# A two-block transformer kernel on one core: the high part of each weight chunk stored with its four channel tiles side by side

**Trace summary.** The page is one execution under the profiler, slowest core; times in us unless marked ns, Lnnn a source line. Parts: engine busy times, 40 slices in busy tenths (PEclk is TensorE's granted clock), DMA queues, the critical chain, the costliest instruction groups (busy, mean ns, idle before and its releaser), DMA issues.

```text
span 2530.4 us, 29267 instructions
## 1 busy us (share of the span) xinstructions
PE 2410.5 (95%) x10750; PEld 1908.9 (75%) x10750; DVE 1356.2 (54%) x2070; ACT 963.0 (38%) x1526; POOL 1116.7 (44%) x554
## 2 busy tenths in 40 slices
PE   4989799999999999889999999998999999999998
PEld 4866577878888878666777888876775668788887
DVE  6889845873533799974566112265566433412222
ACT  3347443331332335754233223335533432422332
POOL 2578512534434639761263444462431014444443
PEclk7999899989999999999999999999997999999999
DMA  6522102525545423220122323322330003233232
GB/s 236 192 83 69 58 26 82 188 92 183 166 153 171 152 73 101 63 73 26 42 83 80 95 91 100 99 76 72 91 84 26 1 26 100 80 95 99 92 99 75
DMA packets 215222, 239.88 MB, mean 95 GB/s; under 512 B 9738, under 2 KB 188746, under 8 KB 215114
## 3 DMA queue, kind: packets, MB, share of 16 engines
q1 hardware_dynamic: 215114, 238.45, 29.9%
HBM read 236.32 MB, written 2.10 MB: 94 GB/s over the span
## 4 chain that ended last, share of the span: by engine, by line
PE 80%; DVE 10%; issue 2%; ACT 1%; POOL 1%; DMA 0%; DVEq 0%; SPq 0%; ACTq 0%; POOLq 0%
PE product L2245 22%; PE product L2246 21%; PE product L2247 21%; DVE side L1668 5%; PE side L2750 2%; PE product L2321 2%; PE side L2548 1%; PE product L2572 1%; PE product L2772 1%; PE side L2760 1%; PE side L2307 1%; PE side L2314 1%; PE side L2341 1%; PE side L2566 1%; PE product L2341 1%
## 5 line engine op out<-in xcount | busy, mean ns | idle before, releaser
L869 POOL TENSOR_TENSOR ring_low<-ring_f,ring_high 128x1024 fp32r<-128x1024 f32 (+1 forms) x350 | 847.3, 2426 | 1260.0 <-ACT ring_high L978 1259.8
L2245 PE MATMUL product<-slot_r,ring_high 128*128 128x512 f32 x2792 | 1107.5, 397 | 43.5 <-ACT slot_f L1162 9.8
L2246 PE MATMUL product<-slot_r,ring_low 128*128 128x512 f32 x2792 | 1094.2, 392 | 0.0
L2247 PE MATMUL product<-slot_r,ring_high 128*128 128x512 f32 x2792 | 1093.9, 392 | 0.0
L2245 PEld LDWEIGHTS product<-slot_r,ring_high 128*128 128x128 f32 x2792 | 529.0, 189 | 173.5 <-issue 32.7
L978 ACT ACTIVATE ring_high<-ring_f 128x1024 fp32r<-128x1024 f32 (+1 forms) x350 | 367.7, 1054 | 704.2 <-DMA ring_f<-in_w_ff 340.9
L2247 PEld LDWEIGHTS product<-slot_r,ring_high 128*128 128x128 f32 x2792 | 528.5, 189 | 112.6
L2246 PEld LDWEIGHTS product<-slot_r,ring_low 128*128 128x128 f32 x2792 | 529.3, 190 | 110.5 <-issue 1.7
L1634 DVE SCALAR_TENSOR_TENSOR va<-product,sqt 128x512 f32<-128x512 f32 x96 | 66.2, 691 | 354.7 <-ACT sqt L1057 353.1
L1668 DVE SCALAR_TENSOR_TENSOR side<-slot_f,cols,side 128x512 f32<-128x512 f32 x332 | 220.6, 744 | 0.0
L1647 DVE TENSOR_TENSOR slot_f<-product,slot_f 128x512 f32<-128x512 f32 x64 | 44.1, 690 | 184.2 <-PE product L2247 184.2
(11 more groups left out here) (282 smaller groups left out, 2201.4 us busy)
## 6 DMA issues: line engine op xcount, KB each, us to landing
ring_f<-in_w_ff SPq DMA_DIRECT2D x128, 512.0 KB, 3.6
slot_f<-in_w_ada SPq DMA_DIRECT2D x48, 1024.0 KB, 6.1
ring_f<-in_w_in SPq DMA_DIRECT2D x96, 512.0 KB, 3.7
ring_f<-in_w_out SPq DMA_DIRECT2D x40, 512.0 KB, 3.5
ring_f<-in_w_up SPq DMA_DIRECT2D x32, 512.0 KB, 3.7
ring_f<-in_w_down SPq DMA_DIRECT2D x32, 512.0 KB, 3.4
slot_f<-in_x SPq DMA_DIRECT2D x4, 512.0 KB, 9.1
ring_f<-in_w_v SPq DMA_DIRECT2D x4, 512.0 KB, 3.8
```

Source lines behind the costliest of these rows:

```text
L869: pool.tensor_tensor(ring_low[:, s, :, 0:n], ring_f[:, s, :, 0:n], ring_high[:, s, :, 0:n].bitcast(F32), ALU.subtract).then_inc(low_ready. ...
L2245: pe.matmul(out_ap, high, rhs_high, start=start, stop=False)
L2246: pe.matmul(out_ap, low, rhs_high, start=False, stop=False)
L2247: return pe.matmul(out_ap, high, rhs_low, start=False, stop=stop)
```

**Timings so far.**

| | before |
|---|---|
| median of three (lowest to highest) | 2536.84 us (2533.47 to 2542.15) |
| profiled execution: its own time | 2532.14 us |
| its span | 2530.4 us |
| mean granted TensorE clock | 0.96 of full speed |
| PE busy (multiplies) | 2410.5 us, 95% |
| PEld busy (weight loads) | 1908.9 us, 75% |
| VectorE (DVE) busy | 1356.2 us, 54% |
| ScalarE (ACT) busy | 963.0 us, 38% |
| GpSimd (POOL) busy | 1116.7 us, 44% |
| multiplies and weight loads of the products (L2245, L2246, L2247) | 2792 of each line; mean 392 to 397 ns and 189 to 190 ns |
| high part on ScalarE (L978) | 350 times, 367.7 us, mean 1054 ns |
| low part on GpSimd (L869) | 350 times, 847.3 us, mean 2426 ns |
| tap additions on GpSimd, 128x512 (L908), two groups | 120 times, mean 1366 and 1460 ns |
| chain that ended last | PE 80% (L2245 22%, L2246 21%, L2247 21%), DVE 10%, issue 2%, ACT 1%, POOL 1% |

**Task.**

```python
def first_block(x, c, w_ada, ...):
    for l in range(DEPTH):                                   # DEPTH = 2
        h = rms_norm(x, g_pre_mix[l]) * (1 + sc_mix) + sh_mix
        y = mixer(h, w_in[l], ..., w_out[l])                 # u = h @ w_in, q/k/v, ..., cat @ w_out
        x = x + gt_mix * rms_norm(y, g_post_mix[l])
        h = rms_norm(x, g_pre_mlp[l]) * (1 + sc_mlp) + sh_mlp
        f = jnp.square(jax.nn.relu(h @ w_ff1[l])) @ w_ff2[l]
        x = x + gt_mlp * rms_norm(f, g_post_mlp[l])
    return x

def second_block(x, ...):
    proj = jnp.einsum('bld,de->ble', rmsnorm(x, attn_norm_w[l]), w_in[l])
    ...
    x = x + jnp.einsum('bld,de->ble', sigmoid(g_a) * y_a + sigmoid(g_b) * y_b, w_out[l])
    u = jax.nn.relu(jnp.einsum('bld,df->blf', rmsnorm(x, mlp_norm_w[l]), w_up[l]))
    x = x + jnp.einsum('blf,fd->bld', u * u, w_down[l])
    return rmsnorm(x, final_norm_w)
```

**Patch.**

`ring_high` keeps its size, and its last two dimensions change places. Where the 256 columns of one channel tile lay behind each other, now the four channel tiles of one column do. A helper gives ScalarE (which writes the high part) and GpSimd (which reads it) the tile in the old order of elements, so that neighbours in their inner loop are 16 bytes apart. The weight loads of TensorE from `ring_high` also go in steps of 16 bytes (4 float32 elements) over their 128 columns. `ring_f` and `ring_low` keep their layout; the number and order of instructions, and the bytes moved, are as before.

```diff
-        ring_high = sb("ring_high", [P, RING, KC, CW], F32R)
+        ring_high = sb("ring_high", [P, RING, CW, KC], F32R)
...
+        def high_columns(s, n):
+
+            return ring_high[:, s, 0:n, :].rearrange("p c k -> p k c")
+
...
-                pool.tensor_tensor(ring_low[:, s, :, 0:n], ring_f[:, s, :, 0:n], ring_high[:, s, :, 0:n].bitcast(F32),
+                pool.tensor_tensor(ring_low[:, s, :, 0:n], ring_f[:, s, :, 0:n], high_columns(s, n).bitcast(F32),
                                    ALU.subtract).then_inc(low_ready.sem, 1)
...
-                act.activation(ring_high[:, s, :, 0:n], ring_f[:, s, :, 0:n], ACT.Copy).then_inc(high_ready.sem, 1)
+                act.activation(high_columns(s, n), ring_f[:, s, :, 0:n], ACT.Copy).then_inc(high_ready.sem, 1)
...
-                        ins = product(bank(o)[0:width, :], ring_high[:, s, kk, c:c + width], ring_low[:, s, kk, c:c + width],
+                        ins = product(bank(o)[0:width, :], ring_high[:, s, c:c + width, kk], ring_low[:, s, kk, c:c + width],
...
-                        ins = product(bank(o + m)[:], ring_high[:, s, kk, at:at + P], ring_low[:, s, kk, at:at + P],
+                        ins = product(bank(o + m)[:], ring_high[:, s, at:at + P, kk], ring_low[:, s, kk, at:at + P],
```

**Estimate beforehand.** The prediction took TensorE to bound the kernel, its product lines being 64% of the chain that ended last. It charged 0 us for the loads and 5 us in all for slower engines: 2542 us, range 2528 to 2625 us.

**After the run.** Change in run time: +3.0%.

| | before | after |
|---|---|---|
| median | 2535.15 us (four runs) | 2615.15 us (four runs, 2611.37 to 2620.27) |
| ratio | | 1.0298, 95% interval 1.0258 to 1.0337 |
| profiled execution: its own span | 2530.4 us | 2618.5 us |
| mean granted TensorE clock | 0.96 | 0.955 |
| ScalarE, GpSimd busy | 963.0, 1116.7 us | 1292.7, 1307.1 us |

The account below looks back on a forecast made before the run.

Parts of the forecast that it names:

- the likeliest case: TensorE's stepped loads still fit beside the multiplies: 0 us from the loads; within 0.3% had chance 0.48.
- its upper part: Range up to 2625 us; slower by over 0.3% had chance 0.46.
- The load doubles its pace and still fits, so TensorE keeps its rhythm, 0 us.: TensorE's weight loads: a stepped load's pace doubles from 0.113 to 0.226 us, just fitting beside the 0.227 us multiply.
- The strongest rival: TensorE: multiplies wait for a stepped load's full end, 0.303 us; 424 us more, about 2960 us; no chance of its own.
- Smaller overruns: TensorE: loads overrunning the 0.227 us by less than in the 2960 us case give any time between.
- The subtraction grows by 1.06 us, hidden in the MLP, an overrun in the convolution; 5 us.: GpSimd: convolution overruns 0.54 us a chunk, some 10 us in each of two layers; half a chance of about 10 us charged.
- the lead of three chunks: ScalarE's copy and GpSimd's subtraction run three chunks ahead of TensorE, which swallows most of the convolution's overrun.
- What the sum left out: ScalarE's copy (1054 ns) may lengthen, three chunks ahead of TensorE; no separate charge for it.

Follow-up runs that it names:

- a second kernel: ScalarE and GpSimd go through the high part in steps of 16 bytes, TensorE's loads contiguous, against the kernel before: ratio 1.0156, median 2578.26 us.

**Why the time came out at 2615 us where no change was the likeliest case.**

The main cause is that TensorE's weight loads in steps slow its multiplies. With the loads alone in steps, ScalarE and GpSimd going through the high part of the weights in the old order, the kernel took 1.016 of before (1.0096 to 1.0224), some 40 of the 80 us, with the multiplies 0.233 us apart in place of 0.227 us. In the profiled execution of the change that pace is 52 of 88 us. The rest comes from ScalarE's and GpSimd's slower passes over the high part, as waits in the convolutions and at the stage boundaries, and more time at the lower clock. With these two alone in steps the kernel took 1.0156 (1.0091 to 1.0221), at the old pace. The whole change took 1.0298, and 1.016 x 1.0156 = 1.032, but the two parts are not simply added in it: one delay of some 19 us in the second run did not occur in the change.

The measured 2615 us lies inside the range of 2528 to 2625 us. That is more the width of the range than insight: its upper part stood for loads that overrun the multiply, but the pace was the same where the load, at 196 ns, didn't overrun.

**"The load doubles its pace and still fits, so TensorE keeps its rhythm, 0 us."** This is the step that failed, and it held the likeliest case. The load's pace did double. In the chunk with 72 columns in place of 128 the loads show it (after the change, stepped and contiguous):

```profile
1793.94 0.21 PEld L2249 LDWEIGHTS product<-slot_r,ring_high 128*72 128x72 f32 x1
1794.17 0.14 PEld L2250 LDWEIGHTS product<-slot_r,ring_low 128*72 128x72 f32 x1
```

With 0.31 and 0.19 us at 128 columns that makes about (0.31 - 0.21) / 56 = 1.8 ns a column in steps against (0.19 - 0.14) / 56 = 0.9 ns. The Trainium skill, page "SBUF — State Buffer", section "Specifications (TRN2)", says that SBUF has 16-byte lines and that an engine needs two hits on a line to run at full speed. The trace agrees for the load's length: with 16 bytes (one hit) it is 309 ns, with 8 bytes (two hits) 196 ns, contiguous 189 ns. But "it fits beside the multiply" didn't make it free. The multiplies came 6.4 ns later each, 51.8 us over 8045 short intervals. That happened at 309 ns and, with steps of 8 bytes, at 196 ns alike (48.0 us), so no sum over the load's length could have found it. That page's rule by itself would give no loss at 8 bytes; the kernel took 1.0126 (1.0061 to 1.0191), and the measurement decides. Why a stepped load delays the multiplies around it, even those whose own load is contiguous, isn't settled. That one stepped load in three makes 15.8 ns a product and two make 19 ns shows that it isn't a fixed price for each load. It happened at the full clock only: at the lower one, 1.2 GHz, the multiplies came 427 ns apart (median) before and 427 ns with stepped loads. With the loads alone in steps the kernel grew by less than the pace (1.6% is 41 us, the pace 51.5 us). The four executions behind that ratio had a granted clock of 0.964 to 0.968 and those of the kernel before 0.952 to 0.965, so a part probably came back as time at the full clock.

**The strongest rival, that a multiply waits for the full end of a stepped load, 2960 us.** Its load time was right, 0.303 us estimated and 0.309 us measured. Its mechanism was wrong: multiplies follow at 0.233 us, before the profile's end of the load. "Smaller overruns" was where the time fell, for another reason than an overrun.

**"The subtraction grows by 1.06 us, hidden in the MLP, an overrun in the convolution; 5 us."** The mechanism was right, the sizes were off both ways, and the lead did not do what was said of it. The growth was 0.54 us (2426 to 2965 ns), half of the estimate. In the last MLP, with ScalarE and GpSimd alone in steps, the growth was 0.0 us, so hidden. In the second layer's convolution GpSimd lost its idle gap, and that stretch grew by 9.3 us in the change, where the loads alone made -0.1 us; the first layer's stretch around its convolution grew by 12.8 us, where the loads alone made 5.5 us. So these two engines cost about 9.4 + 7.3 = 17 us there against the 5 us charged, although the subtraction grew by only half of what was assumed: the lead of three chunks didn't swallow it. With the subtraction alone in steps the kernel took 1.0071 (1.0047 to 1.0094), some 18 us, but mostly by a path that the prediction didn't have. While GpSimd ran 13 operations without a gap, one VectorE operation, 0.76 us long in the median, lasted 23.44 us; ScalarE then stood still 14.4 us for VectorE, GpSimd 14.5 us for ScalarE's high part, and TensorE 6.6 us for GpSimd's low part. The Trainium skill, page "GPSIMD Engine Reference", section "Performance pitfalls for Q7 kernels", puts the bound for GpSimd's reads at steps of more than 8 bytes and the price at half again. The trace agrees on the bound (2459 ns at 8 bytes, 2953 ns at 16) and shows 22% for this subtraction of two operands, of which one steps.

**What the sum left out.** ScalarE's write in steps nearly doubles the copy, 1054 to 2057 ns. The prediction said that it may grow and charged nothing. Alone that costs 1.0027 (0.9991 to 1.0063), no loss clear of noise; together with GpSimd's it belongs to the 40 us. And some VectorE operations didn't finish while a subtraction ran: a 128x4 operation that took 0.17 us in the kernel before took 2.86 us, as long as the subtraction that began with it. In the kernel before such a chain at the end of the first layer is on the path that sets the end. Around it (840 to 900 us before) the change cost 8.5 us, the loads alone 2.5 us, and ScalarE and GpSimd alone 5.6 us.

**What to carry to other kernels.**

Don't judge a change to the stationary operand's layout by whether the weight load still fits beside the multiply: time three neighbouring multiplies, since even loads that lasted 7 ns more made the multiplies come 2.6% later. Keep each operand contiguous for the engine that reads it most often. Where GpSimd shares a stage with VectorE and has under a tenth of idle time, a fifth more on one of its operations was not hidden by a lead of three chunks. Look there for VectorE operations that last far longer than elsewhere, as one did for the whole of GpSimd's gapless run, and follow each wait back to its first cause: with the subtraction alone in steps, the low part for which TensorE waited was late because of VectorE.

**What the runs showed of the hardware that was not expected.**

- Weight loads in steps of 8 or 16 bytes (fp32r, 128 columns) move the distance of 128x512 multiplies from 0.227 to 0.233 us, the same for both steps, with loads of 196 and 309 ns. One stepped load in three gives 0.232 us in the mean. At the lower clock (1.2 GHz) the median distance is 427 ns with and without steps.
- ScalarE's copy of 128x1024 elements took 1054 ns contiguous, 1130 ns when writing in steps of 8 bytes and 2057 ns in steps of 16.
- GpSimd's subtraction took 2426, 2459 and 2965 ns with one operand at 4, 8 and 16 bytes.
- One VectorE SCALAR_TENSOR_TENSOR (128x512, 0.76 us in the median) lasted 23.44 us while GpSimd ran 13 operations without a gap, and ended 0.56 us after the last; in a second kernel 23.47 us, and again 0.56 us after the last.
